# Attention by head pairs with weights turned by a diagonal product, projections merged with rope, and the edges of the expert stages opened

## The diff under test

It has five parts.

- Gates: the table is laid out by tiles (tile, expert p, row i, token), so that a tile is written in long rows and a gate row is read in pieces of 512 B, one for each tile (it was one row of 2 KB or 1 KB). The last tile is written in four parts of 32 experts p, and the block no longer waits for it: the stage of the experts waits for the parts. The loops over sets are unrolled.
- u tables: the buffers of the one-hot rows are the buffers of the first four u tables, and these are fetched as soon as the last products have read them.
- Sliding-window layer: q, k and v projections and rope are one block, k first.
- `attend` takes pairs of heads: two scores in two banks, the mask added on TensorE by a product with the identity, maximum of both from the banks, exponential from the banks, and instead of dividing the weights and transposing them a product with a diagonal of the reciprocal sums. ScalarE copies the first head's turned weights, VectorE the second's.
- Expert stage: each group of four experts is scattered and added while the next group runs, its loops over groups are unrolled, and the last group's scatter, the final norm and the store (in four parts) follow in the same block.

```diff
 def peer_scatter(...):
+        A, B = tables[:, 0:4:2], tables[:, 1:4:2]
...
             @block.sync
             def _(sp):
-                for tile in range(tiles):
-                    sp.wait_ge(taken.h, taken.at(4 + (tile + 1) * TURNS * 4))
-                    sp.dma_start(gates[:, :, tile * P:tile * P + P].rearrange("i p t -> p i t"), stage[tile % 2][:]).then_inc(written[tile % 2].h, DMA_DONE)
-                for w in written:
-                    sp.wait_ge(w.h, w.at(DMA_DONE * tiles // 2))
+                for tile in range(tiles - 1):
+                    sp.wait_ge(taken.h, taken.at(2 * PER * (tile + 1)))
+                    sp.dma_start(gates[tile], stage[tile % 2][:]).then_inc(written[tile % 2].h, DMA_DONE)
+                for x in range(2):
+                    sp.wait_ge(joined.h, joined.at(2 * (ALL - 1 + x)))
+                    for j in range(2 * x, 2 * x + 2):
+                        fetch_u(k, sp, tables, u, j)
+                sp.wait_ge(taken.h, taken.at(2 * ALL))
+                last.write(sp, gates, stage[(tiles - 1) % 2])
+                for tile in range(max(0, tiles - 3), tiles - 1):
+                    sp.wait_ge(written[tile % 2].h, written[tile % 2].at(DMA_DONE * (tile // 2 + 1)))

+class LastTile:
+    PARTS = 4
+    ROWS = NK // PARTS
...
+    def write(self, eng, gates, stage):
+        for n in range(self.PARTS):
+            rows = slice(n * self.ROWS, (n + 1) * self.ROWS)
+            eng.dma_start(gates[self.tile, :, rows], stage[:, rows]).then_inc(self.landed[n].h, DMA_DONE)

 def experts_wide(...):
-                    sp.dma_start(gb[:, j], gates[bass.ds(s * 4 + j, 1)].rearrange("a p t -> (a p) t")).then_inc(g_in[j].h, DMA_DONE)
+                    sp.dma_start(gb[:, j].rearrange("p (a t) -> p a t", t=P), gates[:, :, bass.ds(s * 4 + j, 1)].rearrange("a p i t -> p a (i t)")).then_inc(g_in[j].h, DMA_DONE)
...
                 for j in range(4):
-                    get_u(0, j, True)
+                    get_u(1, j, False)
+                last.wait(sp, 0)
                 for j in range(4):
                     get_g(0, j, True)
-                for j in range(4):
-                    get_u(1, j, False)
                 period(0, True)
+                last.wait(sp, 1, 2, 3)

 def experts_narrow(...):
-                for j in range(RAW):
-                    get(0, j, True)
+                last.wait(sp, 0)
+                for j in range(HALF):
+                    get_g(0, j)
+                    get_v(0, j)
+                for j in range(HALF, RAW):
+                    get_g(0, j)
+                last.wait(sp, 1, 2)
+                for j in range(HALF, RAW):
+                    get_u(0, j)
+                last.wait(sp, 3)
+                for j in range(HALF, RAW):
+                    get_v(0, j)

+def attend(k, pairs, nk, scale, ident, begin=()):
...
             def _(pe):
+                        if t >= 2:
+                            pe.wait_ge(expd.h, expd.at(2 * (t - 1)))
+                        for e, (qT, kT, _, _) in enumerate(pairs[t].heads):
+                            m = pe.matmul(slot(t)[:, e], qT, kT, start=True, stop=mask is None)
+                        if mask is not None:
+                            b, hidden = mask
+                            for e in range(2):
+                                m = pe.matmul(slot(t)[:, e, b * P:b * P + P], ident, hidden, start=False, stop=True)
...
+                        for e in range(2):
+                            for b in range(nb):
+                                m = pe.matmul(tb[:, e, b * P:b * P + P], s[:, n % RING, e, b * P:b * P + P], diag[:, n % RING, e], start=True, stop=True)
...
+                        blocks = [(b, e) for b in range(nb) for e in range(2)]
+                        if pairs[n].heads[0][3][0] == pairs[n].heads[1][3][0]:
+                            blocks.sort(key=lambda x: x[1])
+                        for b, e in blocks:
+                            _, _, vs, (rows, c0) = pairs[n].heads[e]
+                            m = pe.matmul(ob[rows, n % 2, c0:c0 + P], vs[b], pT[:, n % 2, e, b * P:b * P + P], start=(b == 0), stop=(b == nb - 1))
             def _(dve):
+                        dve.tensor_reduce(both(t, MX), slot(t), AX.X, ALU.max).then_inc(maxed.h, 1)
+                            dve.scalar_tensor_tensor(out=both(t, NEGMX), in0=both(t, MX), scalar=-scale, in1=sinks[1], op0=ALU.mult, op1=ALU.min).then_inc(neg.h, 1)
...
+                        dve.reciprocal(both(n, INV), total).then_inc(inv.h, 1)
+                            dve.tensor_scalar(diag[:, n % RING, e], ident, col(n, INV, e), None, ALU.mult).then_inc(normed.h, 1)
...
+                        dve.tensor_copy(pT[:, n % 2, 1], tb[:, 1, 0:nk]).then_inc(copied_b.h, 1)
             def _(act):
+                        for e in range(2):
+                            act.activation(s[:, t % RING, e], slot(t)[:, e], ACT.Exp, bias=col(t, NEGMX, e), scale=scale, accum_out=col(t, SUM, e)).then_inc(expd.h, 1)
...
+                        act.activation(pT[:, n % 2, 0], tb[:, 0, 0:nk], ACT.Copy).then_inc(copied.h, 1)

+def swa_qkv(k, hT, qT, kT, v, neg_sinks, params, later, tables, w_q, w_k, w_v, w_out):
...
+                for n in range(N):          # 2 chunks of k, 8 of q
+                    chunk(n)                # 8 products
+                    if n >= 2:
+                        swap(n - 2)         # rope's product
+                tokens(0)                   # v
...

 def moe_experts(...):
...
+                            if i and u == 0 and n in (1, 3):
+                                pe.wait_ge(y_taken.h, y_taken.at(4 + 4 * i))
+                                if n == 3:
+                                    pe.wait_ge(added.h, added.at(PAIRS * (i - 1) + 2))
+                                for c in (n - 1, n):
+                                    scatter_pair(i - 1, c, pd[:, c % 2])
...
+                pe.wait_ge(y_taken.h, y_taken.at(4 + NE))
+                for c in range(PAIRS + BEHIND):
+                    if c < PAIRS:
+                        scatter_pair(GROUPS - 1, c, sums(c))
+                    if c >= BEHIND:
+                        pe.wait_ge(squared.h, squared.at(c - BEHIND + 1))
+                        for x in range(PAIR):
+                            n = PAIR * (c - BEHIND) + x
+                            m = pe.matmul(pg[:, 0, 0:SEQ], CONSTS(consts, "one"), sq[:, n], start=(n == 0), stop=(n == DC - 1))
...
+                        if i == GROUPS - 1 and u == 3:
+                            act.activation(rstd[:, 0:1], CONSTS(consts, "one")[:, 0:1], ACT.Sqrt)
...
+                for c in range(0, DC, PAIR):
+                    sp.wait_ge(scaled.h, scaled.at(c + PAIR))
+                    sp.dma_start(out[:, c:c + PAIR], x2[:, c:c + PAIR]).then_inc(sent.h, DMA_DONE)
```

More of the change, by code:

```diff
@@ L1738, in peer_select, with peer_scatter @@
         x.done(2 * DMA_DONE)
-def peer_scatter(k, selT, T, consts, gates, even, terms):
+def peer_scatter(k, selT, T, consts, gates, even, odd, tables, u, terms, last):
     nc = k.nc
@@ L1781, in _ @@
                 dve.wait_ge(ready.h, ready.at(1))
[L1782 to L1794, removed]
+                for n in range(ALL):
+                    x, t0 = n % 2, n * SET
+                    if n >= 2:
+                        dve.wait_ge(widened.h, widened.at(n - 1))
+                    dve.tensor_tensor(is_first[:, x], number4, marks(0, t0), ALU.is_equal).then_inc(first.h, 1)
+                    if n >= 2:
+                        dve.wait_ge(gated.h, gated.at(n - 1))
+                    dve.tensor_tensor(is_second[:, x], number4, marks(1, t0), ALU.is_equal).then_inc(second.h, 1)
+                    dve.wait_ge(second.h, second.at(n + 1))
+                    if n >= 2:
+                        dve.wait_ge(joined.h, joined.at(2 * n - 2))
+                    gate = selT[:, 2, t0:t0 + SET].rearrange("p (q a n) -> p q a n", n=1, a=2).broadcast_to([P, SET // 2, 2, P])
+                    dve.tensor_tensor(B[:, x].rearrange("p (q a) n -> p q a n", a=2), by_token(is_second[:, x]), gate, ALU.mult).then_inc(gated.h, 1)
                 terms.vector(dve)
@@ L1798, in _ @@
             def _(pe):
[L1799 to L1806, removed]
+                for n in range(ALL):
+                    x = n % 2
+                    for b in range(2):
+                        if b == 0:
+                            pe.wait_ge(widened.h, widened.at(n + 1))
+                            pe.wait_ge(gated.h, gated.at(n + 1))
+                        if n >= 2:
+                            pe.wait_ge(taken.h, taken.at(2 * n + b - 3))
                         for a in range(4):
-                            n = 4 * (b % 2) + a
-                            m = pe.matmul(ps[:, b, a * P:a * P + P], B[:, x, n], A[:, x, n], start=True, stop=True)
+                            m = pe.matmul(ps[:, 2 * x + b, a * P:a * P + P], B[:, x, 4 * b + a], A[:, x, 4 * b + a], start=True, stop=True)
```

(114 more changed lines are left out.)

413 lines of the change are left out of this document (217 added, 196 removed).

## The program it belongs to

```python
for i in range(2):                         # first block
    x = x + g1 * (gdn_mixer if i == 0 else swa_mixer)(modulate(rmsnorm(x)))
    x = x + g2 * peer_ffn(modulate(rmsnorm(x)))   # i == 0: the context too
x = rmsnorm(x, final_g)

def swa_mixer(...):                        # 16 q heads, 4 kv heads of 64
    q, k = rope(q), rope(k)                # latents only
    s = q @ [k_context, k_latent].T * 64 ** -0.5   # latents further than 128: -1e30
    p = softmax([s, sink])                 # the sink's column is dropped behind it
    return (p @ [v_context, v_latent]) @ w_out

def peer_ffn(h):                           # 16384 = 128 x 128 experts of one row each
    # 8 heads choose 16 experts each by product keys: idx (i, p), gate = softmax(score)
    act = gelu(u[idx] . h) * gate
    return sum(act * v[idx])

# second block
x = x + concat(pool(x), mlstm(x), attention(x)) @ w_out
x = x + softmax(q @ k_mem.T * 128 ** -0.5) @ v_mem @ wo        # 4 heads of 128
x = x + sum over 16 experts of scatter(gate * swiglu_e(tokens_e))   # 32 tokens each
return rmsnorm(x, final_norm_g)
```

## Where the time went without the edit

| what | measured |
|---|---|
| median of 3 runs | 4393.68 us |
| profiled execution, its own time and its span | 4398.47 us, 4396.5 us |
| busy: TensorE, VectorE, ScalarE | 3641.3, 2193.0, 1568.2 us (83%, 50%, 36%) |
| write of one 8 MB gate tile, issue to landing (6 of them) | 30.3 us |
| L3403, expert products in four 32-column parts: 2048 of 512 columns | 336.5 us busy, 760 ns each |
| layer 0 experts, 1190 to 2160 us | TensorE busy 939.39 us, DMA share 0.47 |
| layer 1 experts, 2614 to 3070 us | TensorE busy 456.00 us, DMA share 0.91, 316 GB/s |
| expert stage of the second block, 3400 to 4375 us | TensorE busy 702.22 us, DMA share 0.96, 406 GB/s |

### Profiler output for the unedited kernel

The page is one execution under the profiler, slowest core; times in us unless marked ns, Lnnn a source line. Parts: engine busy times, 40 slices in busy tenths (PEclk is TensorE's granted clock), DMA queues, the critical chain, the costliest instruction groups (busy, mean ns, idle before and its releaser), DMA issues. The chain is left out here.

```text
span 4396.5 us, 57886 instructions
## 1 busy us (share of the span) xinstructions
PE 3641.3 (83%) x19667; PEld 2641.3 (60%) x19667; DVE 2193.0 (50%) x4291; ACT 1568.2 (36%) x2649; POOL 181.8 (4%) x358
## 2 busy tenths in 40 slices
PE   7968977968699999999788469999887776777776
PEld 5747965437588888888557459999666322222222
DVE  4535643899566666666275968888432100000001
ACT  4424432128444444444142356666321111110111
POOL 0016510000000000000000000000100000000000
PEclk8988988979899999999899789999878888877888
DMA  5320021516744454454212099997304799999996
GB/s 185 115 78 14 13 99 49 210 58 176 240 173 168 184 191 162 172 191 167 80 39 87 4 302 341 311 311 259 129 25 164 327 428 427 428 427 427 428 428 260
DMA packets 331810, 909.61 MB, mean 207 GB/s; under 512 B 46592, under 2 KB 167168, under 8 KB 306176
## 3 DMA queue, kind: packets, MB, share of 16 engines
q1 hardware_dynamic: 331648, 907.42, 54.7%
HBM read 854.38 MB, written 52.95 MB: 206 GB/s over the span
## 5 line engine op out<-in xcount | busy, mean ns | idle before, releaser
L1965 PE MATMUL pd<-h_parts,u_parts 128*128 128x512 f32 x2048 | 472.3, 391 | 38.3 <-DVE u_parts L2051 38.3
L1978 PE MATMUL po<-act_parts,v_parts 128*128 128x512 f32 x2048 | 483.4, 393 | 9.4 <-DVE v_parts L2056 2.8
L1965 PEld LDWEIGHTS pd<-h_parts,u_parts 128*128 128x128 f32 x2048 | 386.2, 189 | 119.3 <-DVE u_parts L2051 38.5
L3403 PE MATMUL pb<-moe_ring_more,moe_xs 128*32 128x512 f32 x2048 | 336.5, 760 | 133.3 <-DMA moe_ring_more<-in_moe_gu 111.8
L1978 PEld LDWEIGHTS po<-act_parts,v_parts 128*128 128x128 f32 x2048 | 383.6, 189 | 104.2 <-DVE v_parts L2056 21.2
L3454 DVE TENSOR_TENSOR moe_hidden<-moe_silu,pg 128x512 f32<-128x512 f32 x16 | 11.0, 688 | 656.3 <-PE pg L3392 489.7
L2169 PE MATMUL pd<-h_parts,u_parts 128*128 128x256 f32 x2048 | 267.9, 284 | 38.2 <-DVE u_parts L2248 38.2
L2169 PEld LDWEIGHTS pd<-h_parts,u_parts 128*128 128x128 f32 x2048 | 264.6, 192 | 49.7 <-DVE u_parts L2248 38.5
L2179 PE MATMUL po<-v_parts,act_parts 128*128 128x512 f32 x1024 | 260.0, 398 | 0.9 <-DVE act_parts L2264 0.9
L395 PE MATMUL ps<-h_terms,w_terms 128*128 128x512 f32 x960 | 225.3, 398 | 36.2 <-DVE w_terms L408 36.2
L2015 ACT ACTIVATE acts<-pd 128x512 f32<-128x512 f32 x128 | 76.5, 598 | 490.9 <-PE pd L1965 490.9
(11 more groups left out here) (491 smaller groups left out, 5823.8 us busy)
## 6 DMA issues: line engine op xcount, KB each, us to landing
moe_ring_more<-in_moe_gu SPq DMA_DIRECT2D x128, 2048.0 KB, 36.3
u_stream<-in_peer_u SPq DMA_DIRECT2D x256, 512.0 KB, 5.9
v_stream<-in_peer_v SPq DMA_DIRECT2D x256, 512.0 KB, 4.4
moe_ring_more<-in_moe_down SPq DMA_DIRECT2D x64, 2048.0 KB, 35.8
ada_ring<-in_ada_w SPq DMA_DIRECT2D x20, 2048.0 KB, 13.5
g_stream<-peer_gates SPq DMA_DIRECT2D x128, 256.0 KB, 5.5
peer_gates<-gate_stage_even SPq DMA_DIRECT2D x3, 8192.0 KB, 30.3
peer_gates<-gate_stage_odd SPq DMA_DIRECT2D x3, 8192.0 KB, 30.3
```

What stands on the lines that cost most here:

```text
L1965: m = pe.matmul(pd[:, j, 0:T], us[:, j, w, c], h[:, w, c], start=(c + w == 0), stop=(c == DC - 1 and w == 1))
L1978: m = pe.matmul(po[:, (c + b) % 4, 0:T], vs[:, j, w, (c + b) * P:(c + b) * P + P], aparts[:, 4 * half + j, w], start=(j + w == 0), stop=(j ...
L3403: m = pe.matmul(pb[32 * q:32 * q + 32, n % 2, :], xs[:, u % 2, c], w[:, c, :], start=(c < 4), stop=(c >= 4))
```

## On the chip

Run time went down by 1.7%.

The kernel after the change takes 4319.16 us (median of 4 runs, 4318.5 to 4319.75) against 4394.9 us before (median of 4 runs, 4391.45 to 4403.1): ratio 0.9825, 95% interval 0.9808 to 0.9842, 75.7 us less. The profiled executions have spans (first to last instruction) of 4396.5 and 4317.2 us, 79.3 us apart, and the same events can be found in both traces.

The account below looks back on a forecast made before the run. The kernel was taken as a chain of stages, the attention bound by TensorE. Savings of 20 + 11 (edges), 11 (rope), 10 (attention), 2 (memory attention) and 15 (end) summed to 69 us: 4325 us, range 4296 to 4346.

Parts of the forecast that it names:

- Rope between the projections: Sliding-window layer: rope, with TensorE mostly idle, woven into the projections costs about 4 us of products and saves 11 us.
- the end of the kernel: Scatter, norm and store at the end, 30.5 us one by one: early groups, pipelining and split store save 15 us.
- the memory attention: Memory attention: the change gives 2 us.
- The edges: Between gate scatter and experts: products run beside the last gate tile's write, saving 20 us in layer 0, 11 in layer 1.
- the last tile's write: End of the gate scatter: 8 MB written in 30.3 us, with the next u tables and gates still queued behind it.
- The attention: Sliding-window attention, bound by TensorE for some 95 us: net 10 us saved.
- The diagonal products: Sliding-window attention: products with a diagonal need twice the instructions of transposes, so 21.9 us becomes about 35.
- scores and outputs of two heads side by side: Sliding-window attention: neighbouring heads use different halves of the array and should overlap, saving near 32 us.
- the mask: Sliding-window attention: the mask adds 9 us.
- The scatter: Gate scatter ahead of the experts: the sum has no term for a change in its own time.
- The danger that was named: Layer 1's experts: 512 B gate pieces bind, 0.9 us more on 128 steps, 115 us, giving 4440 us; slower 0.03.

## Review

### Why the prediction was right, and which of its terms were not

The forecast was 4325 us with a range of 4296 to 4346, and 4319.16 us was measured. The kernel is a chain of stages, and time saved in one moves the end by as much. The main cause of the 76 us is the sum of four things, in the profiled executions: the two edges between gate scatter and experts, 34.3 us (18.6 and 15.7); the attention of the sliding-window layer, 18.7 us; rope woven into the projections, 14.2 us; scatter, norm and store behind the last expert, 14.2 us. The gate scatter, which makes the experts' table of gates, gives 8.9 us back, as a changed order of two operations on VectorE costs 12.

- Rope between the projections was put at 11 us and gave 14.2; the end of the kernel was put at 15 and gave 14.2, which came back (30.5 us from the first scatter product to the end instead of 16.3) when the old end was put back; the memory attention was put at 2 and gave 2.8 (31.73 to 28.93 us). These terms held. Rope is read from the traces alone: TensorE's idle time from the weights' issue to the first score fell from 23.7 to 13.6 us, and each of rope's ten pairs of products now holds the projections up by 0.43 us, some 4 us as forecast. No run puts the old rope blocks back, and the 3 us beyond the forecast stay open.
- The edges were put at 20 + 11 us and gave 18.6 + 15.7. The sum came close, but its mechanism was half of what happened. The step that failed here: the last tile's write was counted at its old 30.3 us, with all that follows queued behind it, so that the gain was to come from products that run beside it. The new layout writes a whole 8 MB tile in 22.7 us. With the overlap taken away but the new layout kept, the kernel took 4331.17 us and the edges lost 16.6 of their 34.3 us. Half of the gain at the edges needs no overlap at all: in layer 0 of that kernel the write ended 25.6 us after its first issue (30.4 before the change), and the first product followed 3.0 us later (7.3), its u tables being there. With the old layout put back the kernel took 4332.17 us and the edges lost 17.3 us, but SyncE then needed 22.35 us to issue the write, which took most of the overlap too; what the length of the write costs alone is not shown.
- The attention was put at 10 us and gave 18.7. The mechanism was right, its sizes were off. The diagonal products were put at 13 us more and cost 9.5 (31.4 instead of 21.9 us); scores and outputs of two heads side by side were put at 32 us less and gave 37.5 (37.4 to 18.1 and 35.5 to 17.3); the mask was put at 9 and cost 11.4. These make 16.6 us less on TensorE, and 2 us of its idle time went too. So the largest mis-sized term is that of scores and outputs, by 5.5 us, and a part of it is not the pairing: for the first 12.5 us of the attention TensorE's granted clock was 0.50 (1.2 GHz) before the change, behind rope blocks in which it had been busy for 2.71 of 7.52 us, and 1.00 (2.4 GHz) after it. The first eight score instructions took 5.8 us there, and eight later ones 4.5. The sum had no term for the clock. At 1.00 in both, two heads one after the other took 5.48 us and a pair takes 4.51, so that 16 pairs save 15.5 us (an estimate from these two times); the other 3.2 us lie in the start and the end of the stage, and no run separates what the clock has in them.
- That two heads overlap is shown: with the same products ordered so that the two heads do not stand next to each other the kernel took 4349.53 us, with the scores back at 39.7 us. The stage lost 31 us, of which 27.7 are the order at a clock of 1.00 (6.24 instead of 4.51 us a pair); the rest falls in its start, where the clock was at 0.50 again for 13.3 us. The Trainium skill, page "TensorEngine Tiling (Array Packing)", section "Key Properties", says that different tiles of the array can load weights and multiply in parallel; the trace agrees, with 64 score instructions of 641 ns in 18.1 us.
- The diagonal itself is a loss within the gain. With the weights divided on VectorE and turned by transposes, all else left, the kernel took 4306.89 us, 12.3 us less: transposes need 16.9 us of TensorE where the products need 31.4, and TensorE sets the pace of the attention.
- The scatter was counted as unchanged. This step failed: it cost 8.9 us more. In the scatter VectorE compares the tokens' two keys with all key numbers and multiplies the second result by the gates. The change compares the first key before the second, so the product stands right behind the comparison whose result it reads, and starts 0.71 us after it instead of 0.60. With the old order put back the kernel took 4305.15 us, 14.0 us less, and a tile 37.43 instead of 39.39 us (37.83 before the change). So the order alone costs 12 us over six tiles, and the rest of the new scatter is slightly faster than the old.
- The danger that was named, gate pieces of 512 B on the read binding layer 1's experts at 0.9 us more for each of 128 steps (a price that no row gave), did not come: in the steady stretch TensorE is busy for the whole time before and after (419 of 419 us and 412 of 412 us) with a DMA share of 0.93 and 0.94.

That the total came so close is in part luck, as errors cancelled: 3.3 us too little for the edges, 8.7 for the attention and 3.2 for rope against 8.9 us of scatter that the sum did not have. The 3.3 us by which the weight stream of the experts is shorter stay open: they did not come back with the old loops, and no run isolates them.

### What to carry to other kernels

Where TensorE sets the pace and products fill half of its rows or columns, look at the order of the instructions first: two heads next to each other halved 37 and 36 us of work, and with the same products in another order the stage took 31 us more, 28 of them at the full clock. Read the granted clock beside such a gain: here up to 3 of the 18.7 us may have come from a clock that no longer fell ahead of the stage. A product that replaces a transpose and a division is no saving when TensorE is the full engine: it cost 12.3 us here. At an edge where a large write ends a stage, lay the table out for the write as long as the reads are hidden, and count the issuing engine's own time for short pieces. On a full VectorE put an operation that is not needed between one and the next that reads its result.

### What the runs showed that was not expected

- Issuing four writes of 2 MB took SyncE 2.30 us with long rows and 22.35 us with pieces of 512 B, though one whole tile of 8 MB in such pieces was issued in 0.38 us in the kernel before, with nothing in flight. A barrier behind the issue then waits for it.
- An operation of VectorE that reads the result of the one just ahead of it, behind a wait for it, started 0.11 us later than one that does not (0.71 and 0.60 us from start to start). The operations are 0.68 us long.
- With the output products of a pair sorted by heads, all 256 took 24.7 us; in the kernel before, where 8 of one head come at a time, 35.5 us. Only 7.4 of the expected 16 us were lost; what still overlaps there stays open.
- With the heads apart the granted clock fell to 0.50 for 13.3 us although TensorE was busy nearly all of the time; with the heads side by side it stayed at 1.00 over the same products.
